# Condition rows first on the scalar queue, LN1 and gate rows through a DRAM scratch, residual work on GpSimd held back

## The diff under test

The six row loads come first on ScalarE's queue, the constant table behind them, and the silu with its wait directly behind that, ahead of the taps, the inputs and all the rest. A DRAM tensor `rows_scratch` is added. `keep` writes a mod row of both groups to it (one DMA per group, four partitions each), and `broadcast` now reads the 2048 columns of a group back to 128 partitions with one DMA. g1 is written ahead of the attention loop, the LN1 rows when they are ready, ahead of the wait for the state's store; each broadcast waits for its writes. The counts that VectorE waits for follow. GpSimd's six instructions over `xres` also wait for `tab_rdy` to reach 2, that is, for both parts of the step tables.

```diff
--- before.py
+++ after.py
@@ -79,6 +79,8 @@
     with ExitStack() as ctx:
         def sb(name, shape, dt=F32):
             return ctx.enter_context(nc.sbuf_tensor(name, shape, dt))
+
+        scratch = nc.dram_tensor("rows_scratch", (3, G, D), F32).ap()
 
         def sem(name):
             return ctx.enter_context(nc.semaphore(name))
@@ -206,7 +208,8 @@
             "o_ps", "o_rms", "o_ready")]
         fin_rdy, state_out = sem("final_state_ready"), sem("state_out")
         yT_ps, yT_ev, cT_ps, cT_ev = [sem(n) for n in ("yT_ps", "yT_evacuated", "cT_ps", "cT_evacuated")]
-        g1_in, mod2_in, row2 = [sem(n) for n in ("g1_broadcast", "ln1_mod_broadcast", "ln1_mod_rows")]
+        g1_in, mod2_in, row2, g1_row, mod2_row = [sem(n) for n in (
+            "g1_broadcast", "ln1_mod_broadcast", "ln1_mod_rows", "g1_rows_kept", "ln1_mod_rows_kept")]
         m_ev, ln_v, ln_s, xn_rdy, h2_rdy, h2T_ps, h2T_v, h2T_s, lg_ps = [sem(n) for n in (
             "m_evacuated", "ln1_var", "ln1_sd", "x_normed", "h2_ready", "h2T_ps", "h2T_dve", "h2T_act", "logits_ps")]
         lmax, lexp, sel_rdy, rk_ps, tab_rdy = [sem(n) for n in (
@@ -352,6 +355,7 @@
             nc.gpsimd.memset(acc, 0.0).then_inc(st_add, 8)
             pool.wait_ge(xn_rdy, 2)
             pool.wait_ge(s_lnb, 32)
+            pool.wait_ge(tab_rdy, 2)
             for g in range(G):
                 nc.gpsimd.tensor_tensor(xres[:, g, :], xres[:, g, :], lng, ALU.mult).then_inc(pch, 1)
             for g in range(G):
@@ -379,7 +383,6 @@
                 ins.then_inc(ach, 1)
                 act.wait_ge(ach, n)
 
-            act.dma_start(const[:, :], table).then_inc(s_const, 16)
             r128 = lambda a: a.rearrange("(k p) -> k p", p=P)
             act.dma_start(rows[0:16, :], r128(c_ctx)).then_inc(s_rows, 16)
             act.dma_start(rows[16:32, :], r128(c[0])).then_inc(s_rows, 16)
@@ -387,6 +390,9 @@
             act.dma_start(rows[40:48, :], r128(conv_ln_g[0])).then_inc(s_rows, 16)
             act.dma_start(rows[48:56, :], r128(conv_ln_b[0])).then_inc(s_rows, 16)
             act.dma_start(rows[56:88, :], r128(b_mod[0, 0:2 * D])).then_inc(s_rows, 16)
+            act.dma_start(const[:, :], table).then_inc(s_const, 16)
+            act.wait_ge(s_rows, 96)
+            nc.scalar.activation(rows[0:32, :], rows[0:32, :], ACT.Silu).then_inc(silu_c, 1)
             act.dma_start(taprow[0:TAPS, :], w_dw[0]).then_inc(s_tap, 16)
             act.dma_start(taprow[TAPS:TAPS + 1, :], b_dw).then_inc(s_tap, 16)
             act.dma_start(xres[:, 0, :], x_prompt[0]).then_inc(s_x[0], 16)
@@ -404,9 +410,6 @@
             for d in range(2):
                 act.dma_start(wgu[RANK * d:RANK * d + RANK, d, :], w_gate_up[0, d]).then_inc(s_wgu, 16)
             act.dma_start(wgu[2 * RANK:2 * RANK + 1, :, :], b_gate).then_inc(s_wgu, 16)
-
-            act.wait_ge(s_rows, 96)
-            nc.scalar.activation(rows[0:32, :], rows[0:32, :], ACT.Silu).then_inc(silu_c, 1)
 
 
             act.wait_ge(xT_ev, 8)
@@ -460,6 +463,18 @@
                                      bias=small[:, 63:64]).then_inc(back_sd, 1)
             evac(4, rs, ACT.Silu)
             segment_out(3)
+
+            def keep(place, signal):
+                for g in range(G):
+                    act.dma_start(scratch[place, g].rearrange("(q j) -> q j", q=NQ),
+                                  modrow[g:97 + g:32, place, :]).then_inc(signal, 16)
+
+            def broadcast(dst, place, signal):
+                for g in range(G):
+                    act.dma_start(dst[:, g, :], scratch[place, g].partition_broadcast(P)).then_inc(signal, 16)
+
+            act.wait_ge(seg_add, 1)
+            keep(0, g1_row)
 
             for gi, g in enumerate((1, 0)):
 
@@ -499,19 +514,15 @@
             act.wait_ge(fin_rdy, 8)
             act.dma_start(new_state[0, 0].rearrange("d h k v -> k d h v"), s0).then_inc(state_out, 16)
 
-            def broadcast(dst, place, signal):
-                for g in range(G):
-                    for q in range(NQ):
-                        r = 32 * q + g
-                        act.dma_start(dst[:, g, q * BANK:(q + 1) * BANK],
-                                      modrow[r:r + 1, place, :].unsqueeze(1).broadcast_to([1, P, BANK])).then_inc(signal, 16)
-
             act.wait_ge(o_rdy, 8)
             act.wait_ge(cT_ps, 4)
-            act.wait_ge(seg_add, 1)
+            act.wait_ge(g1_row, 32)
             broadcast(g1b, 0, g1_in)
             act.wait_ge(row2, 1)
+            keep(1, mod2_row)
+            keep(2, mod2_row)
             act.wait_ge(state_out, 16)
+            act.wait_ge(mod2_row, 64)
             broadcast(G2b, 2, mod2_in)
             broadcast(B2b, 1, mod2_in)
             for g in range(G):
@@ -1160,7 +1171,7 @@
             v.tensor_tensor(modrow[:, 1, :], modrow[:, 1, :], lnrow[:, 1, :], ALU.add).then_inc(row2, 1)
 
 
-            dve.wait_ge(g1_in, 128)
+            dve.wait_ge(g1_in, 32)
             for p in range(2):
                 dve.wait_ge(used, PRE_UNITS - SEG_UNITS + (p - 1) * PASS_UNITS)
                 for g in range(G):
@@ -1181,7 +1192,7 @@
                 link(v.reciprocal(small[:, 42 + g:43 + g], small[:, 40 + g:41 + g]))
 
                 if g == 0:
-                    dve.wait_ge(mod2_in, 256)
+                    dve.wait_ge(mod2_in, 64)
                 link(v.scalar_tensor_tensor(h2[:, g, :], xres[:, g, :], small[:, 36 + 2 * g:37 + 2 * g],
                                             G2b[:, g, :], ALU.subtract, ALU.mult))
                 v.scalar_tensor_tensor(h2[:, g, :], h2[:, g, :], small[:, 42 + g:43 + g], B2b[:, g, :],
```

## The computation

```python
mod = (silu(cond) @ w_mod + b_mod)[:, None, :]
sh1, sc1, g1, sh2, sc2, g2 = split(mod, 6)
m, s_f, s_b = mixer(x * (1 + sc1) + sh1, ...)      # gated linear attention + convolution, then w_out
x = layernorm(ALPHA * x + g1 * m, ln1_g, ln1_b)     # LN1
f = moe(x * (1 + sc2) + sh2, ...)                   # 16 experts, 4 groups, top 2 of the best group
x = layernorm(ALPHA * x + g2 * f, ln2_g, ln2_b)
```

## The kernel as it stood

| | us |
|---|---|
| median of 3 runs | 1846.32 (1846.32 to 1854.79) |
| the profiled execution | 1850.47 |
| its span, first to last instruction | 1848.6 |
| TensorE busy with matmuls | 1464.4 (79%) |
| VectorE busy | 425.9 (23%) |
| ScalarE busy | 139.4 (8%) |
| GpSimd busy | 61.8 (3%) |

### One profiled run, no edit

How to read it: one execution, slowest core, us unless ns; L and a number is a source line. 1 busy time by engine, 2 the same in 40 slices (tenths; PEclk the granted TensorE clock), 3 DMA queues, 4 the chain that set the end, 5 groups by cost and what they waited for, 6 DMA issues and landing times.

```text
span 1848.6 us, 17870 instructions
## 1 busy us (share of the span) xinstructions
PE 1464.4 (79%) x6799; PEld 621.1 (34%) x6800; DVE 425.9 (23%) x820; ACT 139.4 (8%) x219; POOL 61.8 (3%) x26
## 2 busy tenths in 40 slices
PE   2889999999799653768777768986998776998762
PEld 0334343344444222233132314431543321444310
DVE  0200069611211137112021202220102210102207
ACT  0001201103200000000000000000000000000001
POOL 1000000100000006000000000000000000000002
PEclk9899999999799856779788789996998878999776
DMA  9994767668499974879999999999976999976992
GB/s 325 386 401 159 267 235 267 252 248 323 184 102 207 207 243 168 362 286 415 415 412 412 415 415 413 408 415 415 326 278 261 414 415 415 349 271 238 414 368 91
DMA packets 141169, 582.25 MB, mean 315 GB/s; under 512 B 13571, under 2 KB 15707, under 8 KB 115404
## 3 DMA queue, kind: packets, MB, share of 16 engines
q1 hardware_dynamic: 129408, 562.07, 77.9%
q10 hardware_dynamic: 11724, 19.69, 7.2%
HBM read 572.28 MB, written 3.15 MB: 311 GB/s over the span
## 4 chain that ended last, share of the span: by engine, by line
PE 52%; DMA 29%; ACTq 7%; DVE 6%; issue 2%; SPq 2%; ACT 1%; DVEq 0%; POOL 0%
PE bank L652 16%; PE bank L922 12%; DMA ring<-in_w_e_up_dram 12%; DMA ring<-in_w_e_down_dram 11%; ACTq L506 7%; PE bank L934 7%; PE bank L904 7%; DMA ring<-in_w_e_gate_dram 3%; PE bank L611 2%; PE bank L954 2%; DMA ring<-in_w_in_dram 2%; DMA work<-modrow 2%; SPq L268 2%; DMA ring<-in_w_mod_dram 1%; PE bank L981 1%
## 5 line engine op out<-in xcount | busy, mean ns | idle before, releaser
L922 PE MATMUL bank<-ring,work 128*32 128x512 f32 (+2 forms) x2048 | 407.9, 685 | 101.7 <-DMA ring<-in_w_e_up_dram 44.7
L652 PE MATMUL bank<-ring,hT 128*128 128x512 f32 x896 | 401.7, 605 | 6.8 <-DMA ring<-in_w_in_dram 3.9
L934 PE MATMUL bank<-ring,work 128*32 128x512 f32 (+2 forms) x1024 | 227.1, 758 | 66.2 <-DMA ring<-in_w_e_down_dram 54.5
L652 PEld LDWEIGHTS bank<-ring,hT 128*128 128x128 f32 x896 | 170.2, 193 | 235.5 <-issue 231.3
L922 PEld LDWEIGHTS bank<-ring,work 128*32 128x32 f32 (+2 forms) x2048 | 114.9, 131 | 380.1 <-issue 171.0
L904 PE MATMUL bank<-work,arena 128*128 128x128 f32 x1024 | 123.6, 284 | 22.3 <-issue 10.8
L904 PEld LDWEIGHTS bank<-work,arena 128*128 128x128 f32 x1024 | 120.9, 199 | 37.6 <-issue 21.6
L934 PEld LDWEIGHTS bank<-ring,work 128*32 128x32 f32 (+2 forms) x1024 | 59.8, 144 | 213.7 <-DMA ring<-in_w_e_down_dram 114.5
L1314 DVE TENSOR_TENSOR arena<-bank,arena 128x512 f32<-128x512 f32 x128 | 79.3, 684 | 216.3 <-PE bank L954 207.8
L1072 DVE SCALAR_TENSOR_TENSOR arena<-work,tapT,arena 128x256 f32<-128x256 f32 x240 | 95.3, 476 | 0.0
L611 PE MATMUL bank<-ring,condT 128*32 128x512 f32 x512 | 72.3, 665 | 25.7 <-DMA ring<-in_w_mod_dram 25.7
(11 more groups left out here) (233 smaller groups left out, 707.6 us busy)
## 6 DMA issues: line engine op xcount, KB each, us to landing
ring<-in_w_e_gate_dram SPq DMA_DIRECT2D x128, 1024.0 KB, 13.6
ring<-in_w_e_up_dram SPq DMA_DIRECT2D x128, 1024.0 KB, 15.0
ring<-in_w_e_down_dram SPq DMA_DIRECT2D x128, 1024.0 KB, 18.1
ring<-in_w_mod_dram SPq DMA_DIRECT2D x96, 1024.0 KB, 10.2
ring<-in_w_in_dram SPq DMA_DIRECT2D x40, 1024.0 KB, 5.0
ring<-in_w_out_dram SPq DMA_DIRECT2D x16, 1024.0 KB, 17.6
work<-modrow ACTq DMA_DIRECT2D x16, 256.0 KB, 21.8
arena<-modrow ACTq DMA_DIRECT2D x8, 256.0 KB, 24.6
```

The lines of the kernel that those rows point to most:

```text
L652: last = mm(ps[bank[k]][:, :], hT[:, kt, g * P:(g + 1) * P], ring[:, n % SLOTS, i * 1024 + hf * BANK:i * 1024 + (hf + 1) * BANK], start=(k ...
L922: last = mm(ps[bank][at:at + rows, :], XT[:, kt, 0:rows], ring[:, i % SLOTS, k * 1024 + hf * BANK:k * 1024 + (hf + 1) * BANK], start=(i < ...
L934: last = mm(ps[bank][at:at + rows, :], weights(i), ring[:, (16 + i) % SLOTS, q * BANK:(q + 1) * BANK], start=(i == 0), stop=(i == FT - 1))
```

## On the chip

Faster: a run takes 3.4% less time than it did.

The changed kernel takes 1787.78 us (median of 4 runs, 1786.48 to 1788.79). The kernel before, run beside it, takes 1850.55 (4 runs, 1846.32 to 1856.94). The ratio is 0.9658, 95% interval 0.9621 to 0.9694: 62.8 us faster. The forecast was 1785, 2.8 us too low, in a range of 1775 to 1802. The profiled spans differ by 1848.6 - 1784.7 = 63.9 us, and these 63.9 can be followed place by place.

The account below looks back on a forecast made before the run. The bound was how early the first expert step starts, since the kernel then streams expert weights. Middle 36.7, router 23.4 and start 1.0 sum to 61.1 us, giving 1785 against the median 1846.32, range 1775 to 1802.

Parts of the forecast that it names:

- Middle: Attention output projection to LN1: with cheaper broadcasts, LN1 starts at about 633.9 rather than 670.65, 36.7 us sooner.
- The memset beside LN1: GpSimd memset of 3.51 us at 633.57, overlapping LN1: 3.2 us later if it blocks; taken as nothing.
- The prediction's eight tiles: Weight tiles behind those done before LN1: need 21.5 us from 625.7, there at 648, last five wanted at 659.
- Router: Expert selection: six stretched VectorE instructions fall from 24.5 to 1.1 us, so the router ends 23.4 us earlier.
- TensorE's part of it does not become late: Router: TensorE's last five tiles of the segment end a little before the selection is ready.
- Step 0: First expert step, now beside GpSimd's six instructions: expected to lose nothing; selects may stall, covered by VectorE's idle time.
- The open term: Step 0: VectorE's four PSUM copies beside GpSimd, costing between nothing and some 16 us; taken as nothing.
- Start: Front of the kernel: silu ahead of the gate weights; 1.0 us gained, bounds 4.5 gained to about 3 lost.
- Broadcasts as dear as before: Rival, middle: six 1 MB broadcasts take 27 us each, only the router's 23.4 is left: 1823; chance 0.05.
- dearer ones: Rival, LN1 broadcast: at 35 us each the kernel is some 26 us slower, 1872; chance 0.03.
- Step 0 pays: Rival, step 0: VectorE's copies stall behind GpSimd, first expert tiles start 16 us late: 1801; chance 0.14.
- The front moves too: Rival, start: one engine's lag does not set the landing, the DMA hole is worth 4.5 us: 1781.7; chance 0.18.

Follow-up runs that it names:

- e10: Changed kernel with the taps' load split into 16 and 15 partitions, plus spare TensorE matmuls in the front, mixer and ahead of the normed rows: 1773.66 us (0.9585).
- e4: Changed kernel with g1 broadcast by eight DMAs from on-chip memory again, LN1 rows still through the scratch: 1786.22 us (0.9644).
- e8: Changed kernel with each scratch broadcast cut into four of 256 KB, still from DRAM: 1787.2 us in one run.
- e7: Changed kernel with GpSimd's residual work held only until the first part of the step tables (tab_rdy 1): 1812.03 us in one run.
- e6: Changed kernel with the taps' load of 31 partitions split into 16 and 15: 1783.5 us in one run.
- e1: Kernel before with only the start changed (silu moved first): 1847.77 us (10 runs), ratio 1.0001.
- e2: Kernel before with only the scratch broadcasts added: 1806.80 us, ratio 0.9759.
- e3: Kernel before with only GpSimd's residual work held until the step tables: 1820.28 us, ratio 0.9844.
- e9: Changed kernel with six spare TensorE matmuls ahead of the wait for the normed rows: 1781.09 us (0.9625).

## Afterwards

### Why the prediction was right, step by step

- **The method held.** All that came before the first expert step came off the whole: 62.2 us at the first expert matmul, 63.9 in the span.
- **Middle, forecast 36.7, measured 36.8.** The bound became VectorE, as the prediction named it. The memset beside LN1 blocked nothing: LN1's first instruction took its 2.35 us at 631.68, inside 631.36 to 634.87. One bound of it was too tight: the four LN1 rows landed in 11.1 us, beyond the 4.9 to 8.0 taken from two rows. It had some 100 us of cover. The prediction's eight tiles, loaded from 625.7 at 390 GB/s, would be there at 647.2, not 648, which changes nothing: TensorE began the last five at 656.74 without a wait for DMA. The two early writes (0.54 and 0.51 us from 428.37) were issued while ScalarE was still at work on earlier copies, ahead of its wait for GpSimd rather than in it; that wait is 1.42 us, before 1.41, so they cost nothing.
- **Router, forecast 23.4, measured 23.7.** No instruction above 0.2 us but for the one PSUM add. "TensorE's part of it does not become late" was off by 1 us: its last five tiles took 7.29 us, not 5.84, and held the matmul that ranks the experts (L897) until 663.96, when the selection was there at 662.99. In e10, as in e4 and e8, VectorE releases it.
- **Step 0, forecast nothing, measured 0.5.** The open term fell to the lower bound: copies from PSUM at 0.62 us beside GpSimd, selects on SBUF stretched but covered. e7 shows the price without the cover: about 25 us, of which the four selects are 16.4 less some 1.1, where the prediction had said about 16 for them.
- **Start, forecast 1.0, measured nothing** that can be told (1.0001, 0.9979 to 1.0023; 1.0 us lies inside). The argument was right, the 1.0 was caution. Its bounds of 4.5 gained and 3 lost stand on no row shown; the row gives 2.6. That one DMA engine was behind is shown by e6; the prediction had not asked which load put it there.
- **The sum, 61.1.** The span gave 63.9. Of the 2.8 above the sum, 2.2 is the earlier start of the projection and 1.8 the expert loop, which no edit touches; the start took 1.0 back. So part of the fit is luck. The 1785 also stood on 1846.32 for the kernel before; beside the result it took 1850.55, against which the sum gives 1789.4, 1.7 above what was measured: a base 4.2 too low and a sum 1.7 too small partly cancelled. That the 2.2 is scatter and not the start's gift is shown by the statistics: 633.1 in the profile of before, 628.8 in e1, 630.6 and 630.7 in e2 and e3, which lack the new start, and 632.8 in the unaltered repeat, which has it. In part it goes with the granted clock in the first four wide passes: three of them took 16.1 to 16.8 us at 0.87 to 0.83 in the profile of before and two 15.5 to 15.7 at 0.90 and 0.89 in that of after, and the fourth ends at 160.1 and at 156.1. That is not all of it: in e9 the fourth ends at 158.3, yet the statistics come at 628.4.
- **The rivals.** Broadcasts as dear as before, and dearer ones: refuted by 5.6 and 11.1 us. Step 0 pays: refuted, since the PSUM copies took 0.62 us beside GpSimd; in e7 step 0 does pay, but by its selects, not by its copies. The front moves too: refuted by e1, whose interval ends at 3.9 us gained, short of 4.5, and by its first mixer matmul, 0.3 us sooner.

What stays open: why the gains of e1 to e3 by their ratios sum to 10 us more than that of the full change. In the profiled executions most of the excess lies in places that no edit touches; that the same holds for the medians, no run proves. Open too is what makes LN1 to the logits take 21.1 us in e4 and e8 and 25.3 in the changed kernel; in e4 and e8 the second transposes take some 2.0 us, in the changed kernel 3.65.

### What to carry to other kernels

When an engine waits for DMA at the start of a stream, ask not how much of the DMA time is idle, but whether one engine is never idle: moving TensorE's start forward won nothing that could be told, splitting a 124 KB load of 31 partitions brought the first mixer tile 5 us forward (how much of that reaches the end, one run does not tell). A row that must reach all partitions is cheaper by way of DRAM than from one partition of SBUF, in issue (sixteen of 256 KB: 9.04 us, before 91.38) and in landing (7.7, before 21.8); it matters only where the row is late. Work on GpSimd that reads SBUF should lie where VectorE reads from PSUM or has slack: the same six instructions cost 24 us in one place and nothing in the next.

### What was not expected of the hardware

- A GpSimd add of 128x512, 1.27 us in the same kernel at 429.95, took 25.64 us in the changed kernel, and in e1 50.05. GpSimd's timeline of the changed kernel:

```profile
297.69 25.64 POOL L345 TENSOR_TENSOR modrow<-modrow,work 128x512 f32<-128x512 f32 x1 [97.62 <-ACT work L452]
323.29 2.58 POOL L341 TENSOR_TENSOR arena<-arena,work 128x512 f32<-128x512 f32 x2
```

  VectorE ran sixty of the convolution's multiply-adds (L1083, two SBUF inputs, 0.474 us each) one behind the other from 298.37 to 322.19, and they were not slowed. The add ends 1.1 us behind the last of them; in e1 it lasts over two such runs of sixty. In the kernel before the same add took 1.56 us, beginning at 301.74. That the multiply-adds keep GpSimd out is what the times suggest; no run removes them. Only GpSimd's own next adds stand behind it; no other engine is seen waiting for it.
- Spare matmuls that compute nothing, together with the split load, made the kernel 12.2 us faster: with them the four wide passes ran at a granted clock of 1.00 and took 13.97 us each, where e6, with the split alone, has two at 0.83 and 16.8 us.
- Where TensorE waits for the tiles, they come in the same rhythm of about 2.7 us before (61.58, 64.29, 66.99, 69.64) and in e1 (63.96, 66.65, 69.30), the first mixer tile 0.3 us apart, though TensorE started 14 us sooner in e1.
